# In the first half of the tokens, GpSimd instead of VectorE adds the last six k tiles of the scaled sub-layer output Y to the residual X

## The chip, the core and the metric

The kernel runs on one core of a Trainium2 chip. It is a hand-scheduled program for five engines: TensorE (PE: matrix products), VectorE (DVE), ScalarE (ACT), GpSimd (POOL) and SyncE (SP: it issues weight loads). The engines run their own instruction lists in order and meet at semaphores. The metric is the device time of one launch in microseconds, smaller is better.

## The reference, cut to what matters

Two layers (DEPTH = 2) run over 512 prompt tokens and 32 sample tokens, all in float32. Around both sub-layers of each layer stands an RMS norm:

```python
h = _rms(x, p['g_mix_pre'])
proj = h @ p['w_in']
...
x = x + _rms(m @ p['w_out'], p['g_mix_post'])
f = jnp.square(jax.nn.relu(_rms(x, p['g_mlp_pre']) @ p['w_up'])) @ p['w_down']
x = x + _rms(f, p['g_mlp_post'])
```

The change concerns only the two lines `x = x + _rms(...)` and what leads from them to the next product.

## The kernel before, in words

**Layout.** Features lie on the 128 partitions, in KT = 8 "k tiles" of 128 features each; the 544 tokens lie along the free axis. `X` and `Y` are [128, 8, 544] float32 in on-chip memory. The tokens are cut in two halves, `HC[0]` with 288 columns and `HC[1]` with 256.

**Products.** Each float32 operand is split in a rounded high part and a low part, and a product is three matmuls (high by high, high by low, low by high). For weights, ScalarE writes `w_hi` (`split_hi`, L1101) and VectorE `w_lo = w_raw - w_hi` (`split_lo`, L1576). For activations, ScalarE writes `h_hi` (`h_chunk`, L1116) and VectorE `h_lo` (`h_rest`, L1582) with one instruction for each k tile, which reads `X` and `h_hi`.

**Renewal.** Between two sub-layers the residual is renewed; there are four renewals, of which three lead to a further product and are written in `renew(l, s)`, one such list for ScalarE and one for VectorE. S = 1, 2 and 3 number the product that follows: S = 1 and S = 3 are the up products of the two layers, S = 2 is the input product of the second layer. In the trace these renewals start at about 621, 1012 and 1622 us. The work goes by half (h = 0, then 1) and by chunk c of k tiles, `CHUNKS = ((0,), (1,), (2, 3), (4, 5), (6, 7))`. For each chunk `x_chunk` issues on VectorE

```python
dve.tensor_tensor(Y[:, kk, HC[h]], Y[:, kk, HC[h]], rn[...], ALU.mult).then_inc(y_scaled, 1)   # L1608
dve.wait_ge(y_scaled, 10 * Y_ + 5 * h + c + 1)
dve.tensor_tensor(X[:, kk, HC[h]], X[:, kk, HC[h]], Y[:, kk, HC[h]], ALU.add).then_inc(x_new, 1)   # L1611
```

Then ScalarE writes `h_hi` of the chunk's k tiles when `x_new` has counted it, and VectorE writes their `h_lo`. `acc_y` (L1597) sums the squares of Y; its sum over the partitions gives `rn` of a half by a logarithm (L1126) and an exponential (L1131) on ScalarE, each behind a load of its function table. In ScalarE's list these two for the second half, and the high part of a weight tile, stand between `h_hi` of k tiles 2, 3 and `h_hi` of k tiles 4 to 7.

**TensorE.** `trio` (its matmuls are recorded at L684) computes three weight tiles against the new h. In the first half it goes k by k: k tiles 0 to 3 feed two tiles each (six matmuls), k tiles 4 to 7 feed two tiles and catch up on two k tiles of the third (twelve matmuls each). It waits for `h_lo` of each k tile.

**GpSimd.** It has an in-order list of low parts (`qk_lo` L613, `pv_lo` L580, `m_lo` L626, `u_lo` L633) and of small DMAs (`pk_raw` L573). Around the renewals S = 1 and S = 3 it has nothing between the last `m_lo` and the first `u_lo`; around S = 2 it has nothing before `pk_raw`.

Of the kernel before, what the change touches and what calls it, by code (L numbers as in the profile page):

```python
# [25 lines left out]
ALU = mybir.AluOpType  # L26
# [30 lines left out]
HC = (slice(0, 288), slice(288, 544))  # L57
CHUNKS = ((0,), (1,), (2, 3), (4, 5), (6, 7))
# [34 lines left out]
def hybrid_encoder(nc, A, out):  # L93
    DEPTH = A["w_in"].shape[0]
    with ExitStack() as ctx:
# [3 lines left out]
        def at(name, shape, dt, offset):  # L99
            size = 4  # L100
            for s in shape[1:]:
                size *= s
            assert offset + size <= nc.sbuf_usable_end, (name, offset + size)
            arena[name] = (offset, size)
            return nc.alloc_sbuf_tensor_at(name, shape, dt, offset=offset)
# [9 lines left out]
        def sb(name, shape, dt=F32):  # L115
            size = 4
            for s in shape[1:]:
                size *= s
            return at(name, shape, dt, room(size))

        def sem(name):
# [4 lines left out]
        X = sb("X", [P, KT, NT])  # L126
# [53 lines left out]
        Y = at("Y", [P, KT, NT], F32, V_AT)  # L180
# [43 lines left out]
            sem, ("x_turned", "par_turned", "par_step", "lam_step", "lam_act"))  # L224
        h_hi_ready, h_lo_ready, x_squared, x_summed, x_ssq, x_rs = map(
            sem, ("h_hi_ready", "h_lo_ready", "x_squared", "x_summed", "x_ssq", "x_rs"))
        y_squared, y_summed, y_ssq, y_rs, y_scaled, x_new = map(
            sem, ("y_squared", "y_summed", "y_ssq", "y_rs", "y_scaled", "x_new"))
        half_done, half_evacuated, first_halves_out, xsq_ready = map(
            sem, ("half_done", "half_evacuated", "first_halves_out", "xsq_ready"))  # L230
        rs_turned, rs_tok_ready = sem("rs_turned"), sem("rs_tok_ready")
# [22 lines left out]
        def own_wait(eng):  # L254


            eng.nop(nofuse=True)
# [51 lines left out]

        def x_count(S):  # L310

            return 10 * (S - 1)

        def x_whole(S):

            return 10 * S

        def squares(l, s):

# [88 lines left out]
        def pre_gain(S, k):  # L408

            return first_gain[:, k:k + 1] if S == 0 else gain(S // 2, k, R_MPRE if S % 2 else R_GPRE)  # L410
# [112 lines left out]
        def _(pool):  # L523
# [22 lines left out]
            def load_gate_weights(l, p):  # L546

                g = 4 * l + p
                need(pool, wg_zero, 1)
                need(pool, gates_done, 2 * g, first=p == 0)  # L550
                own_wait(pool)
                for u in range(2):
                    for j, name in enumerate(("w_rg", "w_ig")):
                        for b in range(2):
                            pool.dma_start(w_gate[64 * b:64 * b + 64, u, j, 64 * b:64 * b + 64],
                                           A[name][l, 4 * p + 2 * u + b]).then_inc(wg_landed, 16)

            def load_past(l, p):

                g = 4 * l + p  # L560
                need(pool, past_turned, g, first=p == 0)
                need(pool, pv_lo_ready, g, first=p == 0)


                if p > 0:
                    need(pool, lru_step, 24 * (g - 1), first=p == 1)
                elif l > 0:
                    pool.wait_ge(x_new, x_whole(2 * l))
                else:
                    pool.wait_ge(x_in_dve, 5)  # L570
                own_wait(pool)
                for m in range(2):
                    pool.dma_start(pk_raw[:, :, m, :], A["cache_k"][l, 0].rearrange("(a t) (m h) d -> m t a (h d)", t=P, m=2)[m][  # L573
                        :, :, P * p:P * p + P]).then_inc(past_landed, 16)
                pool.dma_start(pv_raw[:], A["cache_v"][l, 0].rearrange("(a t) h d -> t a (h d)", t=P)[
                    :, :, 256 * p:256 * p + 256]).then_inc(past_landed, 16)

            def past_lo(g):
                pool.wait_ge(pv_hi_ready, g + 1)
                pool.tensor_tensor(pv_lo[:], pv_raw[:], pv_hi[:].bitcast(F32), ALU.subtract).then_inc(pv_lo_ready, 1)  # L580

            def store_k(l, p, m):

                g = 4 * l + p
                pool.wait_ge(k_staged, 2 * g + m + 1)
                c = 512 * m + P * p
                own_wait(pool)
                pool.dma_start(out["prompt_k"][l, 0].rearrange("(g t) h d -> t g (h d)", t=P)[:, :, c:c + P],
                               stage[:, m, 1:5, :]).then_inc(stored[m], 16)
                pool.dma_start(out["sample_k"][l, 0].rearrange("t h d -> t (h d)")[:, c:c + P], stage[0:NS, m, 0, :]).then_inc(stored[m], 16)  # L590

            def store_v(l, p):

                n = TL * l + 12 * p
                pool.wait_ge(evacuated, n + 5)
                own_wait(pool)
                pool.dma_start(out["prompt_v"][l, 0].rearrange("(g t) h d -> t g (h d)", t=P)[:, :, 256 * p:256 * p + 256],
                               v_rows_at(p)).then_inc(v_stored, 16)
                pool.wait_ge(evacuated, n + 6)
                own_wait(pool)  # L600
                pool.dma_start(out["sample_v"][l, 0].rearrange("t h d -> t (h d)")[:, 256 * p:256 * p + 256], v_sample_at(p)).then_inc(v_stored, 16)

            for l in range(DEPTH):
                for p in range(4):
                    g = 4 * l + p
                    if p == 0:
                        load_past(l, 0)
                    else:
                        past_lo(g)
                    for i in range(4):  # L610

                        pool.wait_ge(qk_hi_ready, 4 * g + i + 1)
                        pool.tensor_tensor(qk_lo[:, i, :], T[:, i % 2, :], qk_hi[:, i, :].bitcast(F32), ALU.subtract).then_inc(qk_lo_ready, 1)  # L613
                        if i >= 2:
                            store_k(l, p, i - 2)
                    if p == 0:
                        past_lo(g)
                    store_v(l, p)
                    if p < 3:
                        load_past(l, p + 1)  # L620

                    load_gate_weights(l, p)
                with pool.Fori(0, KT) as i:
                    pool.wait_ge(m_hi_ready, KT * l + i + 1)
                    own_wait(pool)
                    pool.tensor_tensor(m_lo[:, i, :], GB[:, i, :], m_hi[:, i, :].bitcast(F32), ALU.subtract).then_inc(m_lo_ready, 1)  # L626
                for c in range(2):
                    with pool.Fori(0, 4) as r:
                        for j in range(4):
                            i = 4 * r + j  # L630
                            pool.wait_ge(u_hi_ready, 32 * l + 16 * c + i + 1)
                            own_wait(pool)
                            pool.tensor_tensor(u_lo[:, i, :], T[:, j % 2, :], u_hi[:, i, :].bitcast(F32), ALU.subtract).then_inc(u_lo_ready, 1)  # L633

            pool.wait_ge(stored[0], 32 * 4 * DEPTH)
            pool.wait_ge(stored[1], 32 * 4 * DEPTH)
# [459 lines left out]
        def _(act):  # L1096
# [10 lines left out]
            def h_chunk(S, h, c):  # L1107

                if S == 0:
                    act.wait_ge(x_in_act, 2 * h + 2)  # L1110
                    act.wait_ge(x_in_dve, 2 * h + 3)
                    act.wait_ge(gain_ready, 1)
                else:
                    act.wait_ge(x_new, x_count(S) + 5 * h + c + 1)
                for k in CHUNKS[c]:
                    act.activation(h_hi[:, k, HC[h]], X[:, k, HC[h]], ACT.Copy, scale=pre_gain(S, k)).then_inc(h_hi_ready, 1)  # L1116

# [454 lines left out]
        def _(dve):  # L1572
# [26 lines left out]
            def x_chunk(l, s, h, c):  # L1599

                Y_ = 2 * l + s
                kk = slice(CHUNKS[c][0], CHUNKS[c][-1] + 1)
                nk = len(CHUNKS[c])
                if c == 0:
                    dve.wait_ge(y_rs, 4 * Y_ + 2 * h + 2)
                    if s == 1:
                        dve.wait_ge(f_gained, 9 * l + 8 + h)
                dve.tensor_tensor(Y[:, kk, HC[h]], Y[:, kk, HC[h]], rn[:, HC[h]].unsqueeze(1).broadcast_to([P, nk, HW[h]]),  # L1608
                                  ALU.mult).then_inc(y_scaled, 1)
                dve.wait_ge(y_scaled, 10 * Y_ + 5 * h + c + 1)  # L1610
                dve.tensor_tensor(X[:, kk, HC[h]], X[:, kk, HC[h]], Y[:, kk, HC[h]], ALU.add).then_inc(x_new, 1)  # L1611

            def renew(l, s):

                S = 2 * l + s + 1
                x_chunk(l, s, 0, 0)
                x_chunk(l, s, 0, 1)
                h_rest(S, 0, 0)
                if s == 1:
# [579 lines left out]
```

## Time and profile before

| what | value |
|---|---|
| median of 3 executions | 2040.4 us (2035.8 to 2043.44) |
| the profiled execution, its own time | 2036.35 us |
| its span, first to last instruction | 2034.6 us |
| PE busy | 1991.7 us (98%) |
| DVE busy | 1062.1 us (52%) |
| ACT busy | 955.4 us (47%) |
| POOL busy | 263.5 us (13%) |
| mean granted TensorE clock | 0.995 of full speed |

TensorE is busy almost throughout; what another engine does shows in the total only where TensorE waits for it.

### The profile page before, as it was taken

The numbers are of one execution on the slowest core, as the hardware profiler recorded it, in microseconds if no ns is written. First come the engines' busy times: TensorE is split into PE (matmuls) and PEld (weight loads), VectorE is DVE, ScalarE is ACT, GpSimd is POOL, SyncE is SP. The second block draws the span as 40 slices with busy tenths as digits, with TensorE's granted clock in tenths as the row PEclk, the third lists the DMA queues.
The fourth block names the chain that finished last, engine by engine and source line by source line (L and its number), as shares of the span: only waits on it lengthen the run. The fifth ranks groups of instructions, "written<-read, shape, count | busy, mean of one in ns | idle before, by whom it ended". The sixth has DMA issues, their size and how long they took to land.

```text
span 2034.6 us, 38848 instructions
## 1 busy us (share of the span) xinstructions
PE 1991.7 (98%) x15734; PEld 1944.4 (96%) x15734; DVE 1062.1 (52%) x1976; ACT 955.4 (47%) x1503; POOL 263.5 (13%) x292
## 2 busy tenths in 40 slices
PE   7999999999999999999999999999999999999997
PEld 7999999999998999999989999999999999999997
DVE  5657575755446432343457566767554374224334
ACT  5465656565236431332364757565732454213323
POOL 2312121100111200120021111120001012002100
PEclk9999999999999999999999999999999999999998
DMA  5323232222232323232313232323232323233321
GB/s 135 98 63 102 63 105 68 82 63 83 87 100 64 92 83 93 84 93 84 103 53 98 63 97 67 96 68 87 68 93 83 103 64 93 83 88 89 90 86 66
DMA packets 308456, 172.00 MB, mean 85 GB/s; under 512 B 7593, under 2 KB 303873, under 8 KB 308321
## 3 DMA queue, kind: packets, MB, share of 16 engines
q1 hardware_dynamic: 300768, 155.47, 26.4%
q0 software_dynamic: 7520, 14.59, 2.5%
q8 instruction: 97, 1.59, 0.3%
q14 instruction: 39, 0.31, 0.1%
q10 hardware_dynamic: 32, 0.04, 0.0%
HBM read 158.86 MB, written 11.21 MB: 84 GB/s over the span
## 4 chain that ended last, share of the span: by engine, by line
PE 82%; ACT 8%; DVE 6%; issue 2%; DMA 1%; SPq 0%; ACTq 0%; DVEq 0%
PE PJ L672 65%; PE PJ L684 4%; PE PJ L845 4%; PE PX L873 2%; ACT w_hi L1101 2%; PE PX L684 1%; PE PX L891 1%; DVE w_lo L1576 1%; PE PX L911 1%; DVE T L1687 1%; PE PX L689 1%; PE PX L927 1%; DMA w_raw<-in_w_in 1%; DVE uc L1817 1%; ACT L1318 1%
## 5 line engine op out<-in xcount | busy, mean ns | idle before, releaser
L1576 DVE TENSOR_TENSOR w_lo<-w_raw,w_hi 128x1024 fp32r<-128x1024 f32 x284 | 384.1, 1357 | 368.4 <-ACT w_hi L1101 367.6
L672 PE MATMUL PJ<-h_hi,w_hi 128*128 128x272 f32 x2304 | 490.6, 294 | 2.6 <-DVE T L1687 1.9
L672 PE MATMUL PJ<-h_hi,w_lo 128*128 128x272 f32 x2304 | 475.8, 289 | 0.0
L672 PE MATMUL PJ<-h_lo,w_hi 128*128 128x272 f32 x2304 | 474.6, 288 | 0.0
L1101 ACT ACTIVATE w_hi<-w_raw 128x1024 fp32r<-128x1024 f32 x284 | 297.8, 1051 | 232.9 <-DMA w_raw<-in_w_down 115.6
L672 PEld LDWEIGHTS PJ<-h_hi,w_hi 128*128 128x128 f32 x2304 | 360.2, 189 | 12.8 <-issue 9.5
L672 PEld LDWEIGHTS PJ<-h_lo,w_hi 128*128 128x128 f32 x2304 | 361.4, 189 | 0.0
L672 PEld LDWEIGHTS PJ<-h_hi,w_lo 128*128 128x128 f32 x2304 | 360.4, 189 | 0.0
L672 PE MATMUL PJ<-u_hi,w_hi 128*128 128x272 f32 x960 | 198.4, 288 | 0.0
L672 PE MATMUL PJ<-u_hi,w_lo 128*128 128x272 f32 x960 | 197.4, 288 | 0.0
L672 PE MATMUL PJ<-u_lo,w_hi 128*128 128x272 f32 x960 | 197.1, 287 | 0.0
L633 POOL TENSOR_TENSOR u_lo<-T,u_hi 128x544 f32 x64 | 87.9, 1374 | 595.5 <-ACT u_hi L1351 595.5
L672 PEld LDWEIGHTS PJ<-u_lo,w_hi 128*128 128x128 f32 x960 | 150.0, 188 | 0.0
L672 PEld LDWEIGHTS PJ<-u_hi,w_hi 128*128 128x128 f32 x960 | 149.5, 188 | 0.2
L672 PEld LDWEIGHTS PJ<-u_hi,w_lo 128*128 128x128 f32 x960 | 149.5, 188 | 0.0
L1347 ACT ACTIVATE T<-T 128x544 f32<-128x544 f32 x64 | 42.1, 658 | 205.9 <-DVE T L1870 197.1
L1251 ACT ACTIVATE s<-s,neg_mx 128x384 f32<-128x384 f32 (+4 forms) x160 | 87.8, 550 | 72.6 <-DVE neg_mx L1783 72.2
L845 PE MATMUL PJ<-w_hi,h_hi 128*128 128x256 f32 x320 | 93.2, 291 | 0.0
L1778 DVE CUSTOM_DVE_ANT_0 s<-PX,bias_p 128x384 f32<-128x384 f32 (+3 forms) x128 | 57.8, 489 | 66.4 <-PE PX L873 58.9
L845 PE MATMUL PJ<-w_hi,h_lo 128*128 128x256 f32 x320 | 89.7, 280 | 0.0
L845 PE MATMUL PJ<-w_lo,h_hi 128*128 128x256 f32 x320 | 89.5, 280 | 0.0
L684 PE MATMUL PJ<-h_hi,w_hi 128*128 128x288 f32 (+1 forms) x192 | 62.1, 323 | 19.8 <-DVE h_lo L1582 14.6
(340 smaller groups left out, 3501.8 us busy)
## 6 DMA issues: line engine op xcount, KB each, us to landing
w_raw<-in_w_in SPq DMA_DIRECT2D x110, 512.0 KB, 3.8
w_raw<-in_w_down SPq DMA_DIRECT2D x64, 512.0 KB, 3.8
w_raw<-in_w_up SPq DMA_DIRECT2D x62, 512.0 KB, 4.1
w_raw<-in_w_branch_attn SPq DMA_DIRECT2D x16, 512.0 KB, 3.8
w_raw<-in_w_branch_lru SPq DMA_DIRECT2D x16, 512.0 KB, 3.7
w_raw<-in_w_out SPq DMA_DIRECT2D x16, 512.0 KB, 3.8
out_prompt_k<-stage POOLq DMA_DIRECT2D x16, 256.0 KB, 2.8
out_prompt_v<-GA POOLq DMA_DIRECT2D x8, 512.0 KB, 4.0
```

Of the source, the lines that this page charges most:

```text
L633: pool.tensor_tensor(u_lo[:, i, :], T[:, j % 2, :], u_hi[:, i, :].bitcast(F32), ALU.subtract).then_inc(u_lo_ready, 1)
L672: mm = pe.matmul(PJ[:, buf, half, 0:HT], w[a], src[b][:, k0 + k, HT * half:HT * half + HT], start=first and k == 0 and a + b == 0, stop=en ...
L684: mm = pe.matmul(o, w[a], src[b][:, k0 + k, HC[h]], start=first and k == 0 and a + b == 0, stop=end and k == KT - 1 and a == 1)
L689: return pe.matmul(PX[:, bank, 0:src.shape[-1]], ones[:], src, start=start, stop=stop)
L845: mm = pe.matmul(o, H[a][:, k, cols(grp)], w[b], start=k == 0 and a + b == 0, stop=k == KT - 1 and a == 1)
L873: mm = pe.matmul(PX[:, u, 0:kw], QK[a][R[u], m, cols(qs)], QK[b][R[u], 2 + m, NS:NS + kw], start=a + b == 0, stop=a == 1)
L891: mm = pe.transpose(PX[:, 2, o], src[:, P * kt:P * kt + P], ident[:])
L1101: act.activation(w_hi[:, n.hi, :, :], raw(n), ACT.Copy).then_inc(w_hi_ready, 1)
L1251: act.activation(buf, buf, ACT.Exp, bias=neg_mx[0:nr, b, 2 * m + u:2 * m + u + 1], scale=SCALE, accum_out=lsum[0:nr, b, 2 * m + u:2 * m + ...
L1347: act.activation(T[:, j % 2, :], T[:, j % 2, :], ACT.Square).then_inc(relu2_done, 1)
L1576: dve.tensor_tensor(low(n)[:], raw(n), w_hi[:, n.hi, :, :].bitcast(F32), ALU.subtract).then_inc(w_lo_ready, 1)
L1778: dve.tensor_tensor_reduce(out=s1_at(qi, u) if m == 0 else s2_at(qi, u), in0=PX[0:nr, u, 0:w], in1=bias_s[:, u, :] if nr == NS else bias_p ...
```

## The change

In the renewals S = 1, 2 and 3, for h = 0 and chunks 2, 3 and 4 (k tiles 2 to 7), VectorE issues only the scaling of Y; GpSimd waits for `y_scaled` and adds the chunk to X, and counts it in a new semaphore `x_new_pool`. ScalarE's `h_hi` of these chunks waits for that one. These are nine additions of 128 x 576 elements. The counts of `x_new` go from ten to seven for each renewal. The last renewal, before the output, stays as it was.

```diff
+            def x_add(l, s, c):
+
+                kk = slice(CHUNKS[c][0], CHUNKS[c][-1] + 1)
+                pool.wait_ge(y_scaled, 10 * (2 * l + s) + c + 1)
+                pool.tensor_tensor(X[:, kk, HC[0]], X[:, kk, HC[0]], Y[:, kk, HC[0]], ALU.add).then_inc(x_new_pool, 1)
...
                     pool.tensor_tensor(m_lo[:, i, :], GB[:, i, :], m_hi[:, i, :].bitcast(F32), ALU.subtract).then_inc(m_lo_ready, 1)
+                for c in range(2, 5):
+                    x_add(l, 0, c)
...
+                if l < DEPTH - 1:
+                    for c in range(2, 5):
+                        x_add(l, 1, c)
...
-                    act.wait_ge(x_new, x_count(S) + 5 * h + c + 1)
+                    if h == 0 and c >= 2:
+                        act.wait_ge(x_new_pool, 3 * (S - 1) + c - 1)
+                    else:
+                        act.wait_ge(x_new, x_count(S) + 2 * h + c + 1)
...
+                if Y_ < 2 * DEPTH - 1 and h == 0 and c >= 2:
+                    return
                 dve.wait_ge(y_scaled, 10 * Y_ + 5 * h + c + 1)
                 dve.tensor_tensor(X[:, kk, HC[h]], X[:, kk, HC[h]], Y[:, kk, HC[h]], ALU.add).then_inc(x_new, 1)
```

VectorE's list in the renewal S = 1, from the scaling of chunk 2 to the low parts of k tiles 4 to 7, before:

```order
L1608 TENSOR_TENSOR Y<-Y,rn 128x2x288
L1611 TENSOR_TENSOR X<-X,Y 128x2x288
L1597 TENSOR_TENSOR acc_y<-acc_y,sq 128x256
L1582 SCALAR_TENSOR_TENSOR h_lo<-X,par,h_hi 128x288
L1608 TENSOR_TENSOR Y<-Y,rn 128x2x288
L1611 TENSOR_TENSOR X<-X,Y 128x2x288
L1582 SCALAR_TENSOR_TENSOR h_lo<-X,par,h_hi 128x288 x2
L1576 TENSOR_TENSOR w_lo<-w_raw,w_hi 128x1024
L1608 TENSOR_TENSOR Y<-Y,rn 128x2x288
L1611 TENSOR_TENSOR X<-X,Y 128x2x288
L1582 SCALAR_TENSOR_TENSOR h_lo<-X,par,h_hi 128x288 x4
```

The same piece of VectorE's list in the changed kernel, whose lines lie 14 further down:

```order
L1622 TENSOR_TENSOR Y<-Y,rn 128x2x288
L1611 TENSOR_TENSOR acc_y<-acc_y,sq 128x256
L1596 SCALAR_TENSOR_TENSOR h_lo<-X,par,h_hi 128x288
L1622 TENSOR_TENSOR Y<-Y,rn 128x2x288
L1596 SCALAR_TENSOR_TENSOR h_lo<-X,par,h_hi 128x288 x2
L1590 TENSOR_TENSOR w_lo<-w_raw,w_hi 128x1024
L1622 TENSOR_TENSOR Y<-Y,rn 128x2x288
L1596 SCALAR_TENSOR_TENSOR h_lo<-X,par,h_hi 128x288 x4
```

The three additions are gone, and nothing else has changed its place. GpSimd's list between the last `m_lo` of the first layer and its first `u_lo`, in the changed kernel:

```order
L632 TENSOR_TENSOR m_lo<-GB,m_hi 128x544
L629 REGISTER_ALU
L629 COMPARE_AND_BRANCH
L586 TENSOR_TENSOR X<-X,Y 128x2x288 x3
L636 UNCONDITIONAL_BRANCH
L636 ISA
L641 ISA
L641 TENSOR_TENSOR u_lo<-T,u_hi 128x544
```

The three additions stand where nothing stood. Three more stand in the same way between the last `u_lo` of the first layer and the DMAs of `pk_raw`, and three behind the `m_lo` of the second layer.

## Rows read from the trace of the kernel before

**Rows 1.** The page: the span, and TensorE's busy time.

```profile
span 2034.6 us, 38848 instructions
PE 1991.7 (98%) x15734; PEld 1944.4 (96%) x15734; DVE 1062.1 (52%) x1976; ACT 955.4 (47%) x1503; POOL 263.5 (13%) x292
```

**Rows 2.** TensorE's waits, 622:636, then 1012:1026: total us, times, longest.

```profile
PE PJ L684 <- DVE h_lo L1582: 4.2, 4, 1.9
...
PE PJ L684 <- DVE h_lo L1582: 3.1, 2, 1.6
PE PJ L684 <- DVE Y L1676: 1.4, 1, 1.4
```

**Rows 3.** Timeline of VectorE, renewal S = 1: start, us, instruction, idle before and its releaser.

```profile
624.24 0.75 DVE L1608 TENSOR_TENSOR Y<-Y,rn 128x576 f32<-128x576 f32 x1
625.03 0.76 DVE L1611 TENSOR_TENSOR X<-X,Y 128x576 f32<-128x576 f32 x1
625.70 0.42 DVE L1597 TENSOR_TENSOR acc_y<-acc_y,sq 128x256 f32<-128x256 f32 x1
626.04 0.51 DVE L1582 SCALAR_TENSOR_TENSOR h_lo<-X,par,h_hi 128x288 fp32r<-128x288 f32 x1
...
628.79 1.22 DVE L1576 TENSOR_TENSOR w_lo<-w_raw,w_hi 128x1024 fp32r<-128x1024 f32 x1
629.92 0.75 DVE L1608 TENSOR_TENSOR Y<-Y,rn 128x576 f32<-128x576 f32 x1
...
631.70 1.81 DVE L1582 SCALAR_TENSOR_TENSOR h_lo<-X,par,h_hi 128x288 fp32r<-128x288 f32 x4 [0.23 <-ACT h_hi L1116]
```

**Rows 4.** Timeline of ScalarE in the same renewal.

```profile
625.82 0.96 ACT L1116 ACTIVATE h_hi<-X,par 128x288 fp32r<-128x288 f32 x2 [1.05 <-DVE X L1611]
626.69 1.04 ACT L1101 ACTIVATE w_hi<-w_raw 128x1024 fp32r<-128x1024 f32 x1
...
631.15 1.80 ACT L1116 ACTIVATE h_hi<-X,par 128x288 fp32r<-128x288 f32 x4
```

**Rows 5.** Timeline of TensorE: first matmul of k tile 1, then of 4.

```profile
626.61 0.40 PE L684 MATMUL PJ<-h_hi,w_hi 128*128 128x288 f32 x1 [1.44 <-DVE h_lo L1582]
...
632.28 0.40 PE L684 MATMUL PJ<-h_hi,w_hi 128*128 128x288 f32 x1 [1.93 <-DVE h_lo L1582]
```

**Rows 6.** Timeline of VectorE during the up products.

```profile
654.17 3.36 DVE L1590 TENSOR_TENSOR acc_x<-acc_x,sq 128x544 f32<-128x544 f32 x3
...
658.15 0.72 DVE L1590 TENSOR_TENSOR acc_x<-acc_x,sq 128x544 f32<-128x544 f32 x1
...
666.91 1.70 DVE L1576 TENSOR_TENSOR w_lo<-w_raw,w_hi 128x1024 fp32r<-128x1024 f32 x1 [2.51 <-ACT w_hi L1101]
```

**Rows 7.** Timeline of GpSimd there; last, `pv_lo`: its durations min/median/max (ns).

```profile
648.84 2.69 POOL L633 TENSOR_TENSOR u_lo<-T,u_hi 128x544 f32 x2 [69.35 <-ACT u_hi L1351]
...
654.46 1.66 POOL L633 TENSOR_TENSOR u_lo<-T,u_hi 128x544 f32 x1 [2.93 <-ACT u_hi L1351]
...
666.16 1.36 POOL L633 TENSOR_TENSOR u_lo<-T,u_hi 128x544 f32 x1 [4.95 <-ACT u_hi L1351]
...
L580 POOL TENSOR_TENSOR pv_lo<-pv_raw,pv_hi x8: 1270/1292/1292, 66.2 to 1332.7; 128x512 fp32r<-128x512 f32 x8
```

**Rows 8.** Timelines of VectorE and ScalarE in the renewal S = 2.

```profile
1015.50 0.75 DVE L1608 TENSOR_TENSOR Y<-Y,rn 128x576 f32<-128x576 f32 x1
...
1023.23 1.80 DVE L1582 SCALAR_TENSOR_TENSOR h_lo<-X,par,h_hi 128x288 fp32r<-128x288 f32 x4 [0.50 <-ACT h_hi L1116]
...
1020.57 0.48 ACT L1126 ACTIVATE rn<-PX,eps_col 128x256 f32<-128x256 f32 x1 [0.28 <-PE PX L689]
```

**Rows 9.** Windows (busy us of PE, PEld, DVE, ACT, POOL; PEclk); then VectorE's timeline.

```profile
1018.00:1020.00 2.00, 2.00 (x9) 1.91 (x9) 1.97 (x4) 1.98 (x3) 0.00 (x0) 0.50 0.00 0
...
1237.62 0.72 DVE L1687 TENSOR_TENSOR T<-PJ,rs 128x544 f32<-128x544 f32 x1 [0.66 <-PE PJ L672]
...
1339.12 0.72 DVE L1687 TENSOR_TENSOR T<-PJ,rs 128x544 f32<-128x544 f32 x1 [2.21 <-PE PJ L672]
```

More of the change, by code:

```diff
@@ L226, in hybrid_encoder @@
             sem, ("h_hi_ready", "h_lo_ready", "x_squared", "x_summed", "x_ssq", "x_rs"))
-        y_squared, y_summed, y_ssq, y_rs, y_scaled, x_new = map(
-            sem, ("y_squared", "y_summed", "y_ssq", "y_rs", "y_scaled", "x_new"))
+        y_squared, y_summed, y_ssq, y_rs, y_scaled, x_new, x_new_pool = map(
+            sem, ("y_squared", "y_summed", "y_ssq", "y_rs", "y_scaled", "x_new", "x_new_pool"))
         half_done, half_evacuated, first_halves_out, xsq_ready = map(
@@ L310, in x_count @@
         def x_count(S):
-            return 10 * (S - 1)
+            return 7 * (S - 1)
         def x_whole(S):
-            return 10 * S
+            return 7 * S
         def squares(l, s):
```

## The prediction

> **What bounds the kernel now.** I read the page first: TensorE is busy for 1991.7 of 2034.6 us [rows 1], so only what TensorE waits for can move the total, and all its idle time together is 43 us. Next I read TensorE's waits in the stretches that the change touches. In the renewal S = 1 it waits four times for `h_lo`, 4.2 us together; in S = 2 3.1 us for `h_lo` and 1.4 us for a Y of VectorE [rows 2]; S = 3 gives the same row as S = 1, figure for figure. So about 13 us are at stake in all, and no version of this change can win more.
>
> Then I read the timelines of the first halves, to see which of these waits matter. TensorE waits 1.44 us before k tile 1 and 1.93 us before k tile 4 [rows 5]. From k tile 4 on it goes through without a wait, because k tiles 4 to 7 bring twelve matmuls each. So the end is set by one moment: when `h_lo` of k tile 4 is there. All before it is made good or lost by then; all behind it moves along with it. VectorE starts that `h_lo` at 631.70, after waiting 0.23 us for ScalarE's `h_hi` [rows 3], which ScalarE starts at 631.15. ScalarE reached that point without a gap from 625.82, when chunk 2 of X was there [rows 4]: two `h_hi`, a weight's high part, two table loads with a logarithm and an exponential. So on the path to k tile 4 stands not VectorE's load of work, but the time at which X of **chunk 2** is ready, plus 5.3 us of ScalarE.
>
> **The change, part by part.**
>
> *The addition itself.* VectorE holds a 576-column addition 0.67 us (625.03 to the next start at 625.70) and signals after 0.76 us [rows 3]. GpSimd takes 1.36 us for 544 columns and 1.29 us for 512 [rows 7]; the line through both gives 1.44 us for 576. That the operand has two rows of 288 in place of one is not in the trace; I take it as free. So each moved addition is 0.7 us later by its duration alone.
>
> *ScalarE.* `h_hi` of k tile 2 can start when GpSimd's first addition ends. If GpSimd starts at once at 625.0, that is 626.5 instead of 625.8, and k tile 4 comes 0.7 to 0.8 us later, as nothing in ScalarE's chain has a gap. So even with VectorE wholly free there is a loss at S = 1 and S = 3. At S = 2 the logarithm waited 0.28 us for TensorE [rows 8], so the loss is some 0.45 us. Together +2.0 us: the lower bound of this part.
>
> *Whether VectorE goes on meanwhile.* During the up products both engines work at once. `w_lo` takes 1.22 us alone, as at 628.79 [rows 3], and 1.70 us at 666.91; there GpSimd's `u_lo` runs from 666.16 to 667.52 and overlaps it by 0.61 us, and VectorE loses 0.48 us of that [rows 6, 7]. At 654.17 three `acc_x` additions take 3.36 us where one alone takes 0.72. `u_lo` is issued at 654.46 behind the first, takes 1.66 us instead of 1.36, and ends at 656.12: it waited 0.3 us for the first addition to end, then the second waited for it. Three times 0.65 us and one time 1.37 make 3.3 us, the measured sum. So the two engines do not share here, they take turns, and the one that asked first goes first. All these VectorE instructions read two operands from SBUF. In the renewal that holds of everything that VectorE has to do meanwhile: scaling, `acc_y`, `w_lo` and `h_lo`. For the first three the rows show the same kind of instruction; `h_lo` is a SCALAR_TENSOR_TENSOR, and no such one overlaps GpSimd in this trace. Its cost is between not blocked and blocked for the rest of GpSimd's addition; I take blocked, since it too reads two SBUF operands and that is what the blocked rows have in common.
>
> The Trainium skill ("SBUF — State Buffer", Who interferes with whom) says it generally: a VectorE instruction with two SBUF inputs contends with a GpSimd instruction that reads SBUF, and the second to issue is blocked entirely. By that rule `h_lo` is blocked and the sum below is 4.8 us; with only the kinds of instruction that the rows show it would be 2.5 us.
>
> *Walk through S = 1 with turns.* The scaling of chunk 2 starts at 624.24, as now, and holds 0.67 us. `acc_y` runs 624.91 to 625.25, since it is queued before GpSimd has its signal (624.99). GpSimd adds 625.25 to 626.69. `h_hi` of k tile 2 follows 0.04 us behind, at 626.73, 0.91 later than now. `h_lo` of k tile 1 waits behind GpSimd: 626.65 against 626.04; TensorE's wait there grows from 1.4 to some 2 us. Scaling of chunk 3: 627.08 to 627.75; `h_lo` of 2 to 628.18; GpSimd 628.18 to 629.6; `h_lo` of 3 to 630.03; `w_lo` (1.13 us between starts, 628.79 to 629.92 [rows 3]) to 631.16; scaling of chunk 4, signal at 631.91; GpSimd 631.98 to 633.4. ScalarE's `h_hi` of k tile 4 ends at 631.15 + 0.91 + 0.55 = 632.6, but GpSimd is in its third addition, so `h_lo` of 4 starts at 633.4: **1.7 us later** than 631.70. From the scaling of chunk 2 to there it is 9.15 us of turns.
>
> *S = 2 and S = 3.* The order is the same, so I lay the 9.15 us on: 1015.50 + 9.15 = 1024.65 against 1023.23 [rows 8], **+1.4 us**. S = 3 repeats S = 1 to 0.02 us: **+1.7 us**. Sum: **+4.8 us**.
>
> *TensorE's clock.* At S = 2 it already falls: granted 0.50, the 1.2 GHz level, in 1018 to 1020 [rows 9], behind two waits of 1.4 and 1.6 us with one short group between. It costs nothing much there, as k tile 4 comes later. Where TensorE has work queued, a fall has a price: in two like places VectorE waits 2.21 us for the product instead of 0.66, with a fall in between [rows 9], so 1.55 us. In the changed kernel TensorE waits some 3 us before k tile 4, right before the stretch without waits. I take one fall more than now to strike there, +1.55 us. Bounds: none, and one in each of the three, +4.65 us.
>
> *What I cost at nothing.* The additions on GpSimd delay nothing behind them: its next `u_lo` starts at 648.84 [rows 7], 15 us after the third addition, and the `pk_raw` DMAs wait for the second half's X anyway. The nine times 0.67 us that VectorE saves go into its waits for GpSimd. The second half has VectorE and ScalarE ahead of TensorE and moves along. The weights have landed. The changed semaphore counts only rename waits.
>
> *Sum.* 4.8 + 1.55 = +6.3 us. The profiled execution of before took 2036.35 us (1.75 us round its span), so this one would take 2042.7. It lies 4 us under the median of 2040.4; the four executions known have a mean of 2039.0. I forecast **2045.3 us**, 6.3 over that mean.
>
> **The rivals.**
>
> *A. `h_lo` is not blocked.* Then k tile 4 follows ScalarE: `acc_y` still delays GpSimd to 625.25, the chain is 0.91 us late at S = 1 and 3, and 0.65 at S = 2: +2.5 us, 2041.5. For it: no row shows such an instruction blocked. Against: its operands are those of the blocked ones.
>
> *B. VectorE really gets ahead, and the kernel is faster.* The two engines would have to work together, and the time of k tile 4 hang on VectorE. The most it could win is all 13 us, 2026. Against: the row at 631.70 names ScalarE as the last to come, and ScalarE waits for chunk 2, which comes later whatever VectorE does.
>
> *C. The clock makes it slower.* If TensorE falls to the low level in all three first halves and stays there for the length of two such falls, it costs 3 x 3.1 = 9.3 us beside the 4.8: +14.1 us, 2053. It decides from 5.4 us of clock on, that is with more than three falls at full price. For it: the waits before k tiles 1 and 4 both grow. Against: falls before k tile 4 are covered, and behind it TensorE is busy.
>
> **How the numbers follow.** A change under 0.5%, 10.2 us, is about what a measurement of this kernel can't tell from none: three executions of before span 7.6 us. The forecast has 0.6, A 0.2, C 0.13, B 0.03; the rest, 0.04, is loss of another kind of a few us. The forecast and A end within 0.5% of the median. C ends outside, and of the forecast's upper end a small part: slower 0.14, faster 0.03, same 0.83. The range goes from A less the scatter of executions (2041.5 less 3.5, 2038) to the forecast with all bounds of the clock, 2039.0 + 9.45 = 2048.5, plus the same scatter and the near side of C: 2052.5.
>
> **What would show it.** Right: GpSimd's X additions at 1.44 us; VectorE's instructions beside them longer by the rest of the addition, `h_lo` too; `h_hi` of k tile 2 0.9 us later behind the scaling of chunk 2; the first `h_lo` of k tile 4 9.15 us after the start of that scaling; TensorE's wait before it near 3 us or more; PEclk at 0.5 in one or more of the first halves. Wrong: `h_lo` at its 0.51 us beside GpSimd's addition (A); waits of TensorE for `h_lo` shorter than now (B); a clock of 0.5 on k tiles 4 to 7 in all three (C). An addition that takes far from 1.44 us would mend the walk: each 0.1 us moves k tile 4 by 0.3 us, three times.

## The result and the profile after

| | before | after |
|---|---|---|
| median of 20 executions | 2038.51 us (2035.8 to 2043.44) | 2042.26 us (2038.56 to 2049.6) |
| the profiled execution | 2036.35 us | 2038.72 us |
| its span | 2034.6 us | 2036.9 us |

The ratio is 1.0022, 95% interval 1.0013 to 1.0031: some 4.5 us slower (2.7 to 6.3; the two medians lie 3.75 us apart), a loss clear of the scatter and well inside the 0.5% that I called no change.

The page of the changed kernel: GpSimd is busy 12.7 us more, VectorE works as long as before.

```profile
span 2036.9 us, 38848 instructions
...
PE 1996.7 (98%) x15734; PEld 1949.7 (96%) x15734; DVE 1062.3 (52%) x1967; ACT 955.8 (47%) x1503; POOL 276.2 (14%) x301
```

That VectorE's sum hardly moved although nine additions are gone is the first sign: [rows 1] had 1062.1 us. The timeline of VectorE in the first half of S = 1, which answers to [rows 3], shows where it went:

```profile
623.39 0.75 DVE L1622 TENSOR_TENSOR Y<-Y,rn 128x576 f32<-128x576 f32 x1
624.06 0.42 DVE L1611 TENSOR_TENSOR acc_y<-acc_y,sq 128x256 f32<-128x256 f32 x1
624.40 1.65 DVE L1596 SCALAR_TENSOR_TENSOR h_lo<-X,par,h_hi 128x288 fp32r<-128x288 f32 x1
625.98 0.74 DVE L1622 TENSOR_TENSOR Y<-Y,rn 128x576 f32<-128x576 f32 x1
626.64 2.09 DVE L1596 SCALAR_TENSOR_TENSOR h_lo<-X,par,h_hi 128x288 fp32r<-128x288 f32 x2
628.65 1.21 DVE L1590 TENSOR_TENSOR w_lo<-w_raw,w_hi 128x1024 fp32r<-128x1024 f32 x1
629.79 0.75 DVE L1622 TENSOR_TENSOR Y<-Y,rn 128x576 f32<-128x576 f32 x1
631.65 1.97 DVE L1596 SCALAR_TENSOR_TENSOR h_lo<-X,par,h_hi 128x288 fp32r<-128x288 f32 x4 [1.11 <-ACT h_hi L1130]
```

and GpSimd's timeline of the same stretch, with its three new additions:

```profile
624.23 1.51 POOL L586 TENSOR_TENSOR X<-X,Y 128x576 f32<-128x576 f32 x1 [45.59 <-DVE Y L1622]
626.80 1.61 POOL L586 TENSOR_TENSOR X<-X,Y 128x576 f32<-128x576 f32 x1 [1.06 <-DVE Y L1622]
630.62 1.40 POOL L586 TENSOR_TENSOR X<-X,Y 128x576 f32<-128x576 f32 x1 [2.20 <-DVE Y L1622]
```

`h_lo` of k tile 1 lies beside the first addition and takes 1.65 us, where it took 0.51 [rows 3]: VectorE is held off for 1.14 us, that is, its instruction takes so much longer. The pair of k tiles 2 and 3 takes 2.09 us beside the second, where two take 0.94 in the kernel before: 1.15 us held off. The two additions in turn take 0.1 and 0.2 us more than the third, which VectorE did not delay. `w_lo`, with GpSimd idle, has its usual 1.21 us.

ScalarE's timeline, to be read against [rows 4]: `h_hi` of k tile 2 waits for GpSimd, and all behind it comes later by the same amount.

```profile
625.77 0.96 ACT L1130 ACTIVATE h_hi<-X,par 128x288 fp32r<-128x288 f32 x2 [1.85 <-POOL X L586]
...
631.10 1.91 ACT L1130 ACTIVATE h_hi<-X,par 128x288 fp32r<-128x288 f32 x4
```

The start of the scaling of chunk 2 is the natural zero, as nothing before it has changed. From there it was 1.58 us to `h_hi` of k tile 2 and 6.91 us to `h_hi` of k tile 4; now it is 2.38 and 7.71, both 0.80 later. TensorE's first matmuls of k tile 1 and of k tile 4, which answer to [rows 5]:

```profile
626.11 0.40 PE L695 MATMUL PJ<-h_hi,w_hi 128*128 128x288 f32 x1 [1.78 <-DVE h_lo L1596]
632.39 0.40 PE L695 MATMUL PJ<-h_hi,w_hi 128*128 128x288 f32 x1 [1.62 <-DVE h_lo L1596]
```

I call D the time from the scaling of chunk 2 to this second matmul. It was 632.28 - 624.24 = 8.04 us and is 632.39 - 623.39 = 9.00 us. At S = 2 it went from 8.30 to 9.00, at S = 3 from 8.04 to 8.98. Together 2.6 us, against 2.4 us between the two profiled executions and 4.5 (2.7 to 6.3) between the many.

TensorE waited less before k tile 4 (1.62 against 1.93 us) and yet started later. The windows say why: it was at half clock just before, so the small groups of k tiles 1 to 3 filled the time. From 626 to 630 the granted clock was 0.61:

```profile
622.00:626.00 4.00, 1.85 (x13) 1.45 (x12) 3.97 (x8) 1.83 (x5) 1.51 (x1) 1.00 0.79 229
626.00:630.00 4.00, 3.89 (x17) 3.72 (x18) 4.00 (x6) 3.95 (x6) 1.61 (x1) 0.61 0.04 11
630.00:634.00 4.00, 2.38 (x17) 2.14 (x16) 2.85 (x7) 3.94 (x7) 1.40 (x1) 0.96 0.00 0
```

The kernel before had 1.00 in this stretch. A wait's length alone would have misled here; D does not.

### The profile page after: what moved, and what is told of

It is laid out like the page before. It is cut to its first block, busy times and chain, and to the rows that moved or that the text cites. A ratio compares the mean times of both kernels' runs of the same rounds, so it can differ in the third digit from the quotient of the medians.

```text
span 2036.9 us, 38848 instructions
## 1 busy us (share of the span) xinstructions
PE 1996.7 (98%) x15734; PEld 1949.7 (96%) x15734; DVE 1062.3 (52%) x1967; ACT 955.8 (47%) x1503; POOL 276.2 (14%) x301
## 4 chain that ended last, share of the span: by engine, by line
PE 82%; ACT 8%; DVE 6%; issue 2%; DMA 1%; POOL 0%; SPq 0%; ACTq 0%; DVEq 0%
PE PJ L683 65%; PE PJ L695 4%; PE PJ L856 4%; PE PX L884 2%; ACT w_hi L1112 2%; PE PX L695 1%; PE PX L902 1%; DVE w_lo L1590 1%; PE PX L922 1%; DVE T L1703 1%; PE PX L938 1%; PE PX L700 1%; DMA w_raw<-in_w_in 1%; DVE uc L1833 1%; ACT L1332 1%
```

## The experiments

The eight stand in the order in which they ran. Each median stands beside that of the kernel before on the same chip.

**1. Only chunk 2 on GpSimd.** In the changed kernel, with the counts of `x_new` to match:

```diff
-                for c in range(2, 5):
+                for c in (2,):
                     x_add(l, 0, c)
```

> Only the addition of chunk 2 (k tiles 2, 3) goes to GpSimd, one in each of the three renewals; chunks 3 and 4 stay on VectorE. I look at D, the time from the start of the scaling of chunk 2 on VectorE to TensorE's first matmul of k tile 4: before 8.04, 8.30 and 8.04 us for S = 1, 2, 3; with all three moved 9.00, 9.00 and 8.98. Theory 1 (ScalarE's chain from the first h_hi of chunk 2 to k tile 4 carries the loss): D = 8.84, some 2.2 us over the kernel before in all, nearly the loss of the full change. Rival (the loss comes from GpSimd's last addition holding VectorE off at k tile 4): D as before, 8.0 to 8.3, and no loss.

Measured: 2039.79 against 2038.34 us, ratio 1.0013 (1.0003 to 1.0023). D = 8.83, 8.83 and 8.84. VectorE again waits for ScalarE at k tile 4 (its timeline, then TensorE's first matmul of that k tile):

```profile
633.05 1.81 DVE L1596 SCALAR_TENSOR_TENSOR h_lo<-X,par,h_hi 128x288 fp32r<-128x288 f32 x4 [0.69 <-ACT h_hi L1130]
```

```profile
633.62 0.40 PE L695 MATMUL PJ<-h_hi,w_hi 128*128 128x288 f32 x1 [0.98 <-DVE h_lo L1596]
```

And ScalarE's list is the one of the changed kernel, 2.37 us from the scaling to `h_hi` of k tile 2 (its timeline; the scaling started at 624.79):

```profile
627.16 0.96 ACT L1130 ACTIVATE h_hi<-X,par 128x288 fp32r<-128x288 f32 x2 [1.85 <-POOL X L586]
...
632.50 1.79 ACT L1130 ACTIVATE h_hi<-X,par 128x288 fp32r<-128x288 f32 x4
```

One addition of three brings 2.1 of the 2.6 us of D, with no addition on GpSimd at k tile 4. So the loss comes through ScalarE's chain and does not need the last addition.

**2. Only chunks 3 and 4 on GpSimd.** The same edit with `(3, 4)`.

> Only the additions of chunks 3 and 4 go to GpSimd; chunk 2 stays on VectorE. ScalarE's h_hi of k tile 2 then starts 1.58 us behind the scaling of chunk 2, as before. Theory with turns at the port: GpSimd's addition of chunk 3 delays the low part of k tile 3, so the weight's low part and the scaling of chunk 4 come later, and the addition of chunk 4 lies over the moment of k tile 4: D = 8.6 us in all three renewals, some +1.5 us in all. Rival (only ScalarE's chain counts): D = 8.04, 8.30, 8.04, no loss.

Measured: 2040.84 against 2038.34 us, ratio 1.0015 (1.0006 to 1.0025). D = 8.66, 8.65 and 8.63, together 1.6 us over before. VectorE's timeline, with the four `h_lo` of k tiles 4 to 7 drawn out to 2.43 us from 1.81, then GpSimd's addition of chunk 4 beside it:

```profile
633.55 2.43 DVE L1596 SCALAR_TENSOR_TENSOR h_lo<-X,par,h_hi 128x288 fp32r<-128x288 f32 x4 [0.66 <-ACT h_hi L1130]
```

```profile
632.98 1.40 POOL L586 TENSOR_TENSOR X<-X,Y 128x576 f32<-128x576 f32 x1 [2.20 <-DVE Y L1622]
```

So the last addition is a second road to such a loss, and in the full change the two overlap: ScalarE is late by 0.80 anyway, and of the turn at k tile 4 only 0.16 shows.

This trace also has a price for the clock. Between the first matmul of k tile 4 and the first of the second half TensorE has queued work only. At S = 2 that took 1030.27 - 1023.80 = 6.47 us in the kernel before, and takes 1035.73 - 1026.70 = 9.03 us here (TensorE's timelines, before and here, then the window here):

```profile
1023.80 0.40 PE L684 MATMUL PJ<-h_hi,w_hi 128*128 128x288 f32 x1 [1.52 <-DVE h_lo L1582]
...
1030.27 0.28 PE L684 MATMUL PJ<-h_hi,w_hi 128*128 128x256 f32 x1
```

```profile
1026.70 0.61 PE L695 MATMUL PJ<-h_hi,w_hi 128*128 128x288 f32 x1 [2.53 <-DVE h_lo L1596]
...
1035.73 0.28 PE L695 MATMUL PJ<-h_hi,w_hi 128*128 128x256 f32 x1
```

```profile
1028.00:1032.00 4.00, 4.00 (x19) 4.00 (x18) 2.36 (x6) 4.00 (x8) 0.00 (x0) 0.50 0.01 2
```

A half clock that reaches behind k tile 4 cost 2.56 us there. In every renewal of the kernel before, of the changed kernel and of experiments 1 and 8 the same piece took 6.46 or 6.47 us.

**3. Idle additions beside the kernel before.** VectorE keeps its work, and GpSimd adds T to itself. Behind the cut, VectorE waits for `shadowed` before it overwrites T after the half; experiment 4 has the same wait and loses nothing.

```diff
+            def shadow(l, s, c):
...
+                pool.wait_ge(y_scaled, 10 * (2 * l + s) + c + 1)
+                pool.tensor_tensor(T[:, :, HC[0]], T[:, :, HC[0]], T[:, :, HC[0]], ALU.add).then_inc(shadowed, 1)
```

> The kernel before, with VectorE's nine additions left where they are, and beside them GpSimd adds T to itself (128 x 2 x 288, two inputs in SBUF, T is overwritten later), released by the same scaling. Nobody waits for it before the end of the half. Turns at the port: each such addition holds VectorE off for 1.15 to 1.2 us; three of them lie ahead of k tile 4, D = 11.0 to 11.3 us, +9 us in all. Rival (GpSimd and VectorE work side by side, the lower parts are slow for another reason): D and the time as before.

Measured: 2047.6 against 2038.34 us, ratio 1.0054 (1.0036 to 1.0072), from four executions. D = 10.44 in all three, 6.9 us together; I had 11.0 to 11.3. Work that nobody reads makes the kernel 11 us (7 to 15) slower. VectorE's timeline from the scaling of chunk 2 on, then GpSimd's first addition:

```profile
625.69 0.75 DVE L1621 TENSOR_TENSOR Y<-Y,rn 128x576 f32<-128x576 f32 x1
...
627.15 1.37 DVE L1610 TENSOR_TENSOR acc_y<-acc_y,sq 128x256 f32<-128x256 f32 x1
...
630.33 1.83 DVE L1595 SCALAR_TENSOR_TENSOR h_lo<-X,par,h_hi 128x288 fp32r<-128x288 f32 x2
...
634.67 2.69 DVE L1595 SCALAR_TENSOR_TENSOR h_lo<-X,par,h_hi 128x288 fp32r<-128x288 f32 x4
```

```profile
626.52 1.72 POOL L588 TENSOR_TENSOR T<-T 128x576 f32<-128x576 f32 x1 [45.59 <-DVE Y L1621]
```

Each of the last three of VectorE is some 0.9 us longer than alone (0.42, 0.94 and 1.81). That is the step that I had wrong: 1.15 to 1.2 us for each. Why an addition of T to itself holds VectorE off for less than one of X and Y, though its own row is longer, stays open. The windows show a second price: TensorE starts k tile 4 at 636.13 and is at half clock for the four microseconds behind it, in which it has no waits. From there to the second half it takes 8.43 us at S = 1 and 8.51 at S = 3, against 6.46. These 4.0 us and the 6.9 in D make the 10.9 us between the spans of the two profiled executions.

```profile
632.00:636.00 4.00, 3.03 (x12) 2.68 (x12) 3.97 (x6) 2.85 (x7) 1.65 (x1) 0.50 0.00 0
636.00:640.00 4.00, 3.87 (x16) 3.87 (x17) 3.90 (x11) 1.72 (x3) 0.00 (x0) 0.50 0.00 0
```

**4. The same with a GpSimd instruction that only writes.** In place of the addition:

```diff
+                pool.memset(T[:], 0.0).then_inc(shadowed, 1)
```

> As the kernel with GpSimd's idle additions, but GpSimd sets T to zero (it writes 128 x 1088 and reads nothing; some 1 us each). Theory (the clash is over reading SBUF): VectorE's instructions keep their durations, D = 8.04, 8.30, 8.04, time as before within 0.5 us. Rival (any GpSimd instruction on SBUF holds VectorE off): three times 0.8 to 1 us, D near 10.5, +7 us in all.

Measured: 2037.86 against 2038.34 us, ratio 1.0002 (0.9991 to 1.0012). D = 8.04, 8.30 and 8.04, the values of before to the last digit. GpSimd's timeline, then VectorE's of the same moment:

```profile
626.46 1.00 POOL L588 MEMSET T<- 128x1088 f32 x1 [45.57 <-DVE Y L1621]
```

```profile
626.44 0.76 DVE L1624 TENSOR_TENSOR X<-X,Y 128x576 f32<-128x576 f32 x1
627.11 0.42 DVE L1610 TENSOR_TENSOR acc_y<-acc_y,sq 128x256 f32<-128x256 f32 x1
```

The instructions overlap almost wholly and neither is longer. So it is not enough that GpSimd is at work and writes SBUF; what the addition has beside that is two operands to read, and I take the turns to be over reading. A GpSimd instruction with one operand was not run. The Trainium skill ("SBUF — State Buffer", Who interferes with whom) makes the same distinction: a VectorE instruction with two SBUF inputs contends with a GpSimd instruction that reads SBUF, not with one that only writes it. The traces agree, with 0.9 to 1.15 us for each reading addition and 0.00 for the other.

**5. Another order, without GpSimd.** If ScalarE's chain sets k tile 4, its order should be worth more than its load. In the kernel before, first in ScalarE's list, then in VectorE's:

```diff
+                h_chunk(S, 0, 3)
                 y_rs_half(l, s, 1)
-                h_chunk(S, 0, 3)
                 h_chunk(S, 0, 4)
...
+                h_rest(S, 0, 3)
                 x_chunk(l, s, 0, 4)
-                h_rest(S, 0, 3)
                 h_rest(S, 0, 4)
```

> The kernel before with two exchanges in the renewals: ScalarE writes h_hi of k tiles 4, 5 before the logarithm and exponential of the second half in place of after them, and VectorE writes their h_lo before the scaling of chunk 4. GpSimd does nothing there. Theory (ScalarE's chain sets k tile 4): h_lo of k tile 4 can start behind the weight's low part, 5.7 us after the scaling of chunk 2 in place of 7.46; D = 6.3 at S = 1 and 3, some 7 at S = 2; k tile 6 comes in time for TensorE. The time falls by 4 to 5 us (0.2%). Rival (VectorE's load bounds the renewal): D falls, but k tile 6 or the second half becomes late by as much, and the time stays.

Measured: 2035.99 against 2036.83 us, ratio 0.9993 (0.9983 to 1.0002). The wait before k tile 4 is gone entirely, in all three renewals. But at S = 1 and 3 a new one stands before k tile 2 of the second half (TensorE's timeline; the scaling of chunk 2 was at 626.90):

```profile
643.23 0.39 PE L684 MATMUL PJ<-h_hi,w_hi 128*128 128x256 f32 x1 [1.30 <-DVE h_lo L1582]
```

That is 16.33 us after the scaling, where in the kernel before TensorE was there after 640.88 - 624.24 = 16.64. The rival was right: of the 1.9 us won before k tile 4 only 0.31 is left 8 us later, and 1.30 of it went into this wait. In VectorE's list the low part of the fourth weight tile stands just there, though its product comes only behind the trio:

```profile
640.23 1.22 DVE L1576 TENSOR_TENSOR w_lo<-w_raw,w_hi 128x1024 fp32r<-128x1024 f32 x1
641.37 0.69 DVE L1608 TENSOR_TENSOR Y<-Y,rn 128x512 f32<-128x512 f32 x1
642.09 0.69 DVE L1611 TENSOR_TENSOR X<-X,Y 128x512 f32<-128x512 f32 x1
642.70 0.88 DVE L1582 SCALAR_TENSOR_TENSOR h_lo<-X,par,h_hi 128x256 fp32r<-128x256 f32 x2
```

**6. The same order, with the nine additions on GpSimd.** The edit of experiment 5 on the changed kernel.

> The same two exchanges on top of the changed kernel with its nine additions on GpSimd. By the turns: X of k tiles 4, 5 is there 5.0 us after the scaling of chunk 2, D = 7.0; then chunk 4 through GpSimd and the exponential on ScalarE make k tile 6 late by some 0.5 us. The time lies 1.5 to 2.5 us under the kernel before, and 2.5 to 3.5 us over the exchange without GpSimd. Rival (GpSimd's additions cost only through ScalarE's order and are free or a gain once that is mended): equal to or below the kernel with the exchange alone.

Measured: 2040.78 against 2036.83 us, ratio 1.0019 (1.0010 to 1.0029): slower than before, where I had it faster, and 4.8 us over experiment 5. The matmul of the second half's k tile 2 comes 640.85 - 623.15 = 17.70 us after the scaling, 1.4 later than in experiment 5:

```profile
640.85 0.39 PE L695 MATMUL PJ<-h_hi,w_hi 128*128 128x256 f32 x1 [1.41 <-DVE h_lo L1596]
```

I had seen the delay at k tile 6 and not the one behind it. GpSimd's additions cost their turns in either order.

**7. And the low part of the fourth weight tile later.** On experiment 5:

```diff
-                split_lo(mlp_tile(l, 0, 0, 3) if s == 0 else pair_tile(l + 1, 0, 3))
                 x_chunk(l, s, 1, 3)
                 h_rest(S, 1, 2)
                 x_chunk(l, s, 1, 4)
                 h_rest(S, 1, 3)
+                split_lo(mlp_tile(l, 0, 0, 3) if s == 0 else pair_tile(l + 1, 0, 3))
                 h_rest(S, 1, 4)
```

> The kernel with the two exchanges, and one more: VectorE writes the low part of the fourth weight tile (1.13 us) ahead of h_lo of the second half's k tiles 6, 7 in place of ahead of its k tiles 2, 3. In the kernel with the exchanges TensorE waited 1.30 us before k tile 2 of the second half at S = 1 and 3. Theory (there VectorE's list is the bound, and that tile is needed only by the product behind the trio): the wait falls to 0.2 us, 2.2 us less in all, so 3 to 5 us under the kernel before (0.15 to 0.25%). Rival (what is won before k tile 4 is always given back further down, by ScalarE or the later tile): no more than 1 us under before.

Measured: 2033.56 against 2037.94 us, ratio 0.998 (0.997 to 0.999): 4.1 us under the kernel before, and the one version that beats both kernels. The same matmul, 638.89 - 623.71 = 15.18 us after the scaling:

```profile
638.89 0.38 PE L684 MATMUL PJ<-h_hi,w_hi 128*128 128x256 f32 x1 [0.18 <-DVE h_lo L1582]
```

**8. Only chunk 4 on GpSimd.** The edit of experiment 1 with `(4,)`.

> Only the addition of chunk 4 (k tiles 6, 7) goes to GpSimd. ScalarE's chain to k tile 4 does not depend on it. It runs some 6.4 to 7.8 us after the scaling of chunk 2, and the h_lo of k tile 4 starts at 7.46. Theory with turns at the port: the last 0.2 us or so of GpSimd's hold fall on that h_lo, D = 8.2 at S = 1 and 3, 8.3 at S = 2, +0.4 us in all. Rival (no turns): D = 8.04. The total can't be told from before.

Measured: 2038.59 against 2037.94 us, ratio 1.0003 (0.9993 to 1.0014). D = 8.28, 8.30 and 8.28. ScalarE's chain to k tile 4 does not need this addition, and yet at S = 1 and 3 it holds the `h_lo` of k tile 4 off for 0.24 us (four take 2.05 in place of 1.81):

```profile
633.14 2.05 DVE L1596 SCALAR_TENSOR_TENSOR h_lo<-X,par,h_hi 128x288 fp32r<-128x288 f32 x4 [1.03 <-ACT h_hi L1130]
```

## Why the prediction held, and where a size was off

The forecast was no change beyond 0.5%, with a loss inside that, at 2045.3 us (2038 to 2052.5). Measured were 2042.26 us and a loss of 4.5 us (2.7 to 6.3) where I had 6.3.

- **What sets the end.** That the moment of k tile 4 counts, and ScalarE's chain before it, is shown: its move of 0.80 us came through in experiment 1 (D 0.79 up at S = 1), though TensorE's wait before k tile 1 had grown by 0.34 as well. I had 0.91.
- **The addition.** 1.44 us expected, 1.40 measured where nothing delays it; so the two rows of 288 cost nothing beyond the line through 512 and 544 columns.
- **Turns at the port.** That GpSimd's reading additions hold VectorE off is shown by experiment 3, that a memset does not by experiment 4, and for `h_lo` directly by 1.65 in place of 0.51. The premise of rival A fell here.
- **The walk: the mis-sized term.** "**+4.8 us**" is 2.6 in D. I let each addition hold VectorE off for its whole 1.44 us. It holds it for 1.15, some 0.25 us less than its own row of 1.40. That is 0.3 us for each of two turns, and VectorE's third scaling came 6.40 us after the first where the walk had 6.92. So GpSimd's third addition was nearly over when `h_hi` of k tile 4 was there, and ScalarE's chain decided, not the 9.15 us of turns: the `h_lo` of k tile 4 began after 8.26 us. Two signs missed with it. TensorE's wait there was 1.62 us, not near 3 or more; and waits shorter than now, which I had named as the sign of rival B, came without B. The spare figure was in [rows 6, 7]: `w_lo` overlapped by 0.61 lost only 0.48, and I read that 0.13 us over.
- **The clock.** I took one fall more than before, for 1.55 us. In the profiled execution TensorE fell in all three first halves (the kernel before: at S = 2 alone), each time before k tile 4, where small groups have room, and it cost nothing that D shows. What is left of the loss, 4.5 less 2.6, is 1.9 us, and the executions differ as a clock that strikes at times would have them: of the 20, twelve with a mean clock of 0.991 or more take 2041.2 us on average, seven with 0.989 or less 2046.9. The scatter grew from 7.6 to 11 us. That is a correlation within one kernel. Experiments 2 and 3 show in rows that a half clock can reach behind k tile 4, and that each such time costs 2.0 to 2.6 us, more than my 1.55. No trace of the changed kernel has one, so how much of the 1.9 us is the clock stays open, as the interval also allows 0.1.
- **Rival A** had the better number for the moment of k tile 4: +2.5 us by ScalarE's chain, where D shows 2.6. Of that, blocked `h_lo` instructions are only the 0.16 us in each renewal. The total could not choose between the two, as 4.5 lies 2.0 us from A's price and 1.8 from mine. That my sum came so near is in part luck: its first term was 2.2 us too large, and the second stands against a rest whose cause is not shown.
- **Rival B** had nothing: VectorE's nine saved additions, 6 us, came back as 7 us of turns. **Rival C** needed more clock than this change brings; experiment 3, with longer waits, went that way: 6.9 us in D and 4.0 behind k tile 4.

## What to carry to other kernels

Before work is moved from VectorE to GpSimd, ask which VectorE instructions run meanwhile. If they read two operands from SBUF and the moved one reads SBUF too, the two engines took turns here: VectorE gives away 0.67 us and is held off for 1.15. And ask first whether VectorE is what the next product waits for; here a chain on ScalarE was, and three exchanges in two lists, without another engine, were worth 4 us where the offload cost 4.5.

## What the runs showed of the hardware

- GpSimd's addition of X and Y, 128 x 576 float32, takes 1.40 us and holds off VectorE's two-operand instructions for 1.15 (an addition of T to itself: 0.9); GpSimd itself waits for a VectorE instruction under way, 0.1 to 0.2 us here.
- A GpSimd memset of 128 x 1088 (1.00 us) disturbs no VectorE addition, and is not disturbed.
- I had not expected TensorE to wait less and be later: a fall of its clock to 1.2 GHz between two waits (granted 0.61 over 626 to 630) shortened the wait behind it from 1.93 to 1.62 us and cost nothing in D. Where the low clock reached queued work, the same matmuls took 8.43 to 9.03 us in place of 6.46.
